# A mixture-of-experts layer on one core: the expert program as a loop, a third block size, and another order of the experts

## The chip, the core and the metric

One core of a Trainium2 chip runs the whole program. TensorE (PE) multiplies, VectorE (DVE), ScalarE (ACT) and GpSimd (POOL) do the element-wise work and start some transfers, and SyncE (SP) starts the loads of weights. The metric is the device time of one execution, in microseconds.

## What is computed

One inference step of two layers, on 384 tokens of width 1024 in fp32: 128 context tokens and 256 latent tokens. A layer is a mixing part (attention, convolution, differential attention and an output projection) and a mixture of experts. The change concerns the experts:

```python
_, top_e = lax.top_k(masked, TOP_K)                 # 2 of 16 experts for each token
gates = ...                                          # their weights, zero for the others
a = jnp.einsum('bld,edf->blef', h, w1)               # 1024 -> 256
g = jnp.einsum('bld,edf->blef', h, w3)               # 1024 -> 256
hid = jax.nn.silu(a) * g * gates[..., None]
return jnp.einsum('blef,efd->bld', hid, w2)          # 256 -> 1024
```

A token goes to two experts, so each layer has 768 rows of work. How they fall on the experts depends on the data. The reference, on its own inputs, gives in layer 0: 225, 186, 105, 91, 60, 27, 26, 23, 11, 5, 5, 2, 2 (three experts without tokens), and in layer 1: 343, 286, 58, 21, 20, 18, 18, 3, 1 (seven without).

## The kernel before

All engines run programs of their own and meet at semaphores. In each layer VectorE computes the routing, ranks the experts by size (largest first), and writes a table `tabu` with, for each rank r, the number of its first block (T_START), of its full blocks (T_FULL) and the kind of its last (T_END). An expert's tokens are cut into full blocks of 128 and a last block, which is "half" where it has at most 64 tokens. SyncE loads the weights of the expert of rank r into one of BUFS = 4 buffers, 2 MB for the up matrices and 1 MB for the down matrix (L397, L402), as soon as the expert four ranks earlier has gone.

A block passes through these steps, each on the engine named:

- GpSimd gathers the tokens of the block (L1633); TensorE transposes them into `xT` (`tokens_T`, L616, eight matmuls), ScalarE copies them out of PSUM (L1005).
- TensorE's up product: a full block has 16 matmuls of 128 x 512 (L629), a half block 32 of 64 x 256, where two strips of 64 columns work at a time (L638).
- ScalarE takes the exponential (L1014), VectorE makes `hid` in four operations (L1508, L1510, L1512, L1515) and raises `hid_ready`.
- TensorE transposes `hid` (`hidden_T_full` L646, `hidden_T_half` L651), ScalarE copies it (L1025).
- TensorE's down product, 8 matmuls (full L659, half L670); ScalarE copies it out (L1041) and stores it to `moe_rows` (L1046), two DMAs a block. After all blocks GpSimd gathers each token's two rows again.

TensorE's order is a software pipeline: up of block i, tokens_T of block i+1, down of block i-1, hidden_T of block i, then the next block. It is written out by hand: the Python loop `for r in range(E)` in the layer loop (`pe.Fori` of L743) calls `stage(L, r, table, end_before)` 16 times, so the program holds 16 copies of all branches. Each stage loads the three numbers of the *next* rank (`expert_table(r + 1)`, loads of L679) between tokens_T and the last down of the previous expert. The sizes steer `If`s (branches of L697, L700, L703, L709, L710, L714, L717, L724); experts without tokens run through their stages by branches alone.

Of the kernel before, what the change touches and what calls it, by code (L numbers as in the profile page):

```python
# [20 lines left out]
ALU = mybir.AluOpType  # L21
# [20 lines left out]
HALF = 64  # L42

# [20 lines left out]
T_FIRST, T_ACTIVE, T_COUNT, T_START, T_LAST, T_NONE, T_END, T_FULL, T_WHO = 0, 1, 2, 3, 19, 20, 21, 37, 53  # L64
# [15 lines left out]
(C_ID, C_SWAP, C_COS, C_SIN, C_MASK, C_LT4, C_NUM, C_TOK, C_PREV, C_ROWS, C_HALF, C_UTRI, C_IOTA) = (  # L80
    0, 128, 256, 512, 768, 832, 848, 880, 892, 1148, 1168, 1176, 1304)
N_KEPT = 1176
N_CONST = 1432
# [70 lines left out]
def hybrid_step_kernel(nc, walls, experts_in, x_in, cond_in, cache_in, bias_in, conv_in, lam_in, lamc_in, gain_in,  # L154
# [7 lines left out]
    with ExitStack() as ctx:  # L162
# [64 lines left out]
        is_half = sb("is_half", [P, COLS], U32)  # L227
# [116 lines left out]
        hid2, silu2 = (v.rearrange("p (j f) -> p j f", j=2) for v in (hid, silu))  # L344
        psA, psB, psC, psD = (psum[:, 0:2, :].rearrange("p a b -> p (a b)"), psum[:, 2, :],
                              psum[:, 4:6, :].rearrange("p a b -> p (a b)"), psum[:, 6, :])
        psD_a, psD_g = (psD.rearrange("p (j v f) -> p j v f", j=2, v=2)[:, :, v, :] for v in range(2))
# [3 lines left out]
        passed = {e: sem(f"passed_{e}") for e in ("sp", "pe", "act", "pool")}  # L351
# [86 lines left out]
        def _(pe):  # L438
# [194 lines left out]
            def up_half_block(L, i, w):  # L633
# [18 lines left out]

            def down_full_block(after, w):
# [10 lines left out]
            def down_half_block(after, w):  # L664
# [10 lines left out]
            def expert_buffer(r):  # L675
                return expert_w[:, r % BUFS * EXPERT:(r % BUFS + 1) * EXPERT]
# [5 lines left out]
            def last_down(L, r, end, after):  # L682

                with pe.If(end > 0):
                    pe.wait_ge(down_in[r % BUFS], (L * (E // BUFS) + r // BUFS + 1) * 16)
                    with pe.If(end > 1):
                        down_half_block(after, expert_buffer(r))
                    with pe.Else():
                        down_full_block(after, expert_buffer(r))
                    stop_here(pe, "pe")  # L690

            def stage(L, r, table, end_before):

                start, full_blocks, end = table
                w = expert_buffer(r)
                pe.wait_ge(up_in[r % BUFS], (L * (E // BUFS) + r // BUFS + 1) * 16)
                with pe.If(full_blocks > 0):  # L697
                    up_full_block(L, start, w)
                with pe.Else():
                    with pe.If(end > 0):  # L700
                        up_half_block(L, start, w)
                    stop_here(pe, "pe")
                with pe.If(end > 0):  # L703
                    tokens_T(L, start + 1)
                    stop_here(pe, "pe")
# [3 lines left out]
                with pe.If(end > 0):  # L709
                    with pe.If(full_blocks > 0):  # L710
                        hidden_T_full(start)
                    with pe.Else():
                        hidden_T_half(start)
                    with pe.If(full_blocks + end > 2):  # L714
                        pe.wait_ge(down_in[r % BUFS], (L * (E // BUFS) + r // BUFS + 1) * 16)
                        stop_here(pe, "pe")
                    with pe.If(full_blocks > 1):  # L717
                        with pe.Fori(1, full_blocks) as j:
                            up_full_block(L, start + j, w)
                            tokens_T(L, start + j + 1)  # L720
                            down_full_block(start + j, w)
                            hidden_T_full(start + j)
                        stop_here(pe, "pe")
                    with pe.If(full_blocks > 0):  # L724
                        with pe.If(end > 1):
                            up_half_block(L, start + full_blocks, w)
                            tokens_T(L, start + full_blocks + 1)
                            down_full_block(start + full_blocks, w)
                            hidden_T_half(start + full_blocks)
                        stop_here(pe, "pe")  # L730
                    stop_here(pe, "pe")
                return following, end
# [10 lines left out]
            with pe.Fori(0, DEPTH) as L:  # L743
# [81 lines left out]
                table, end = expert_table(0), None  # L825
                for r in range(E):
# [952 lines left out]
```

## Time and profile before

| | |
|---|---|
| median of 3 runs | 1068.98 us (1068.83 to 1070.32) |
| profiled execution | 1068.16 us, span 1066.3 us |
| mean granted TensorE clock | 0.886 of full speed |
| PE busy / DVE / ACT / POOL | 800.7 / 345.6 / 213.9 / 123.0 us |
| up products of the experts, layer 0 (first to last start) | 350.51 to 511.54 us |
| up products of the experts, layer 1 (first to last start) | 875.64 to 1006.77 us |
| expert loads | 22 of 2 MB and 22 of 1 MB |
| blocks run | 10 full and 18 half |

Times inside the trace count from the start of the span. TensorE shows as PE (matmuls) and PEld (weight loads); its sequencer, which takes branches, register loads and waits, is written PEq or PEldq. In the chain of waits, "issue" is time for which no releaser shows, so the engine's own sequencer held it.

### The profile page before, as it was taken

The page shows a single profiled execution, that of the slowest core. Times are in us where ns is not written, and L with a number is a line of the kernel's source. Part 1 is how long each engine was busy: PE and PEld are TensorE (multiplying, and loading weights), DVE is VectorE, ACT ScalarE, POOL GpSimd, SP SyncE. Part 2 cuts the span into 40 slices and gives each one's busy share as a digit, 9 for nine tenths or more (in the row PEclk, how much of TensorE's full clock was granted, in tenths as well). Part 3 has the DMA queues.
Part 4 walks back from the last instruction along what each step waited for, and adds up shares of the span by engine and source line. Part 5 has one row for each costly group of instructions (what it writes and reads, how often), then busy time and mean ns, then how long its engine had stood idle before and what let it go on. Part 6 is the DMA issues. An engine that isn't in the chain of part 4 may idle for free.

```text
span 1066.3 us, 14079 instructions
## 1 busy us (share of the span) xinstructions
PE 800.7 (75%) x4044; PEld 514.3 (48%) x4044; DVE 345.6 (32%) x756; ACT 213.9 (20%) x513; POOL 123.0 (12%) x181
## 2 busy tenths in 40 slices
PE   4899998789980797867509999977899528987810
PEld 2675554457860353534208655544577514454500
DVE  1102103842757122111064021046527642221126
ACT  1310003542010122222124000044510001222210
POOL 0310100010120010012044000000001110011021
PEclk9999998999975799989758999989999559998965
DMA  9952493783254977897275422328420368569441
GB/s 379 367 219 87 161 415 136 282 354 118 88 209 177 356 242 271 339 386 285 63 286 220 157 80 79 118 70 322 193 79 11 129 241 340 192 220 349 164 142 63
DMA packets 39840, 223.63 MB, mean 210 GB/s; under 512 B 5008, under 2 KB 5840, under 8 KB 22832
## 3 DMA queue, kind: packets, MB, share of 16 engines
q1 hardware_dynamic: 19008, 155.50, 37.6%
q0 software_dynamic: 12240, 50.22, 13.3%
q10 hardware_dynamic: 8480, 16.33, 4.3%
q8 instruction: 81, 1.33, 0.5%
q14 instruction: 31, 0.25, 0.1%
HBM read 194.70 MB, written 27.33 MB: 208 GB/s over the span
## 4 chain that ended last, share of the span: by engine, by line
PE 60%; DVE 13%; issue 10%; DMA 5%; PEld 5%; ACT 3%; PEldq 2%; POOL 1%; ACTq 1%; POOLq 0%; DVEq 0%; SPq 0%
PE psum L499 18%; PE psum L629 7%; PE psum L638 7%; PE psum L496 6%; PE psum L584 4%; PE psum L670 3%; PE psum L659 3%; PEld psum L584 3%; DMA big<-in_weights 3%; PE psum L616 3%; PE psum L448 2%; PE psum L604 2%; DMA shared<-moe_rows,ridx 1%; DVE mxs L1211 1%; PE psum L462 1%
## 5 line engine op out<-in xcount | busy, mean ns | idle before, releaser
L499 PE MATMUL psum<-big 128*128 128x384 f32 x576 | 190.9, 488 | 2.7 <-issue 2.7
L499 PEld LDWEIGHTS psum<-big 128*128 128x128 f32 x576 | 108.6, 190 | 78.6 <-issue 8.3
L638 PE MATMUL psum<-big,shared 128*64 128x256 f32 x576 | 77.4, 428 | 33.3 <-issue 33.3
L1508 DVE TENSOR_SCALAR shared<-shared 128x128 f32<-128x128 f32 (+1 forms) x28 | 7.0, 251 | 258.1 <-ACT shared L1014 258.1
L584 PE MATMUL psum<-big 128*128 128x256 f32 x384 | 83.9, 380 | 2.0 <-ACT big L951 1.8
L629 PE MATMUL psum<-big,shared 128*128 128x512 f32 x160 | 79.6, 656 | 6.3 <-issue 4.0
L584 PEld LDWEIGHTS psum<-big 128*128 128x128 f32 x384 | 72.6, 190 | 12.9 <-issue 3.2
L638 PEld LDWEIGHTS psum<-big,shared 128*64 128x64 f32 x576 | 51.9, 155 | 54.7 <-issue 41.4
L496 PE MATMUL psum<-big 128*128 128x256 f32 x288 | 68.9, 400 | 7.6 <-DMA big<-in_weights 3.9
L448 PE MATMUL psum<-const,big 128*128 128x128 f32 x160 | 31.4, 308 | 51.4 <-ACT big L841 28.0
L496 PEld LDWEIGHTS psum<-big 128*128 128x128 f32 x288 | 57.1, 201 | 18.1 <-ACT big L848 7.5
L462 PE MATMUL psum<-big,condT 128*32 128x256 f32 x768 | 49.6, 393 | 20.6 <-DMA big<-in_weights 15.8
L448 PEld LDWEIGHTS psum<-const,big 128*128 128x128 f32 x160 | 19.6, 162 | 75.5 <-issue 63.9
L629 PEld LDWEIGHTS psum<-big,shared 128*128 128x128 f32 x160 | 32.8, 210 | 47.5 <-issue 44.5
L616 PE MATMUL psum<-const,shared 128*128 128x128 f32 x240 | 35.2, 292 | 19.4 <-DMA shared<-h_rows,gcol 19.4
L670 PE MATMUL psum<-big,shared 128*64 128x512 f32 x144 | 38.2, 652 | 15.3 <-issue 11.9
L1193 DVE TENSOR_TENSOR wide<-psum,const 128x256 f32<-128x256 f32 x16 | 6.8, 425 | 131.0 <-PE psum L511 131.0
L462 PEld LDWEIGHTS psum<-big,condT 128*32 128x32 f32 x768 | 30.7, 113 | 36.6 <-issue 25.1
L1005 ACT ACTIVATE shared<-psum 128x1024 f32<-128x1024 f32 x30 | 30.7, 1025 | 78.2 <-PE psum L616 77.7
L616 PEld LDWEIGHTS psum<-const,shared 128*128 128x128 f32 x240 | 31.0, 194 | 31.3 <-DMA shared<-h_rows,gcol 19.6
L1630 POOL COPY gcol<-gidx 128x1 uint32 x30 | 5.7, 189 | 293.3 <-PE psum L616 230.7
L920 ACT ACTIVATE big<-psum,mxs 128x384 f32<-128x384 f32 (+1 forms) x72 | 36.1, 507 | 11.6 <-issue 5.9
(217 smaller groups left out, 912.6 us busy)
## 6 DMA issues: line engine op xcount, KB each, us to landing
big<-in_weights SPq DMA_DIRECT2D x80, 1024.0 KB, 6.9
big<-in_experts SPq DMA_DIRECT2D x22, 2048.0 KB, 11.4
big<-in_experts SPq DMA_DIRECT2D x22, 1024.0 KB, 8.6
moe_rows<-ln_b POOLq DMA_DIRECT2D x3, 3584.0 KB, 25.4
moe_rows<-shared ACTq DMA_DIRECT2D x20, 256.0 KB, 5.9
moe_rows<-shared ACTq DMA_DIRECT2D x36, 128.0 KB, 6.8
ln_b<-in_ln POOLq DMA_DIRECT2D x4, 1024.0 KB, 6.3
gate_b<-mod_rows POOLq DMA_DIRECT2D x4, 1024.0 KB, 7.3
```

The costliest lines, as they stand in the source:

```text
L448: ins = pe.transpose(out[:, k * P:(k + 1) * P], src(k), ident)
L462: ins = pe.matmul(out[32 * g:32 * g + 32, :], condT[:, k, :], w[n][:, k, :], start=(k == 0), stop=(k == KC - 1), skip_group_check=True)
L496: ins = pe.matmul(bank(name)[:, 0:256], hT[:, k, part * P:(part + 1) * P], w[piece][:, k, :], start=(k == 0), stop=(k == KC - 1))
L499: ins = pe.matmul(bank(name)[:, 0:T], w[piece][:, k, part * P:(part + 1) * P], hT[:, k, :], start=(k == 0), stop=(k == KC - 1))
L584: ins = pe.matmul(y[:, 256 * n:256 * n + 256], mix[:, k, t * P:(t + 1) * P], w[:, k, :], start=(k == 0), stop=(k == KC - 1), skip_group_ch ...
L616: ins = pe.transpose(psA[:, k * P:(k + 1) * P], xg[b].rearrange("p (a k) -> p a k", k=KC)[:, :, k], ident)
L629: ins = pe.matmul(psD, xT[:, k * P:(k + 1) * P], w[:, 2 * DE * k:2 * DE * k + 2 * DE], start=(k == 0), stop=(k == KC - 1))
L638: ins = pe.matmul(psD[HALF * j:HALF * j + HALF, 0:DE], xT[:, k * P:k * P + HALF], w[:, 2 * DE * k + DE * j:2 * DE * k + DE * j + DE], star ...
L659: ins = pe.matmul(psC[:, 512 * n:512 * n + 512], hidT[:, k * P:(k + 1) * P], w[:, UP + D * k + 512 * n:UP + D * k + 512 * n + 512], start= ...
L670: ins = pe.matmul(psC[HALF * n:HALF * n + HALF, 0:512], hidT[:, HALF * k:HALF * k + HALF], w[:, UP + D * k + 512 * n:UP + D * k + 512 * n ...
L920: ins = act.activation(probs[:, i % 3, m, 0:nk], src, ACT.Exp, bias=mxs[:, i % 3, m:m + 1], accum_out=rsum[:, i % 3, m:m + 1])
L1005: act.activation(xT, psA, copy).then_inc(xT_ready, 1)
```

## The change

It has three parts.

- **A loop.** TensorE's 16 copies of `stage` become a `Fori` of four turns with four stages each, one for each weight buffer; the blocks of an expert become an inner `Fori`. As the rank is now known at run time only, the table is read by four loads with a computed address (`table`: start, kind of the end, blocks, full blocks), at the head of the stage they belong to. The built program of TensorE goes from 10,233 instructions to 5,382; the body of the four-turn loop has about 1,950 of them, some 490 a stage.
- **A third kind of block**, "quarter", for a last block of at most 32 tokens: 32 up matmuls of 32 x 128 in four strips, 8 down matmuls of 32 x 256, a `hid` of 64 columns instead of 128, and four stores of 32 x 256 instead of two. ScalarE and VectorE get one more nested `If` for it. The weights are packed in other units for it, with their sizes unchanged.
- **The order.** The rank of an expert becomes min(2 rank, 2 active - 1 - 2 rank): largest, smallest, second largest, second smallest, and so on. By the counts above the blocks (f full, h half, q quarter) run in layer 0 as ff, q, fh, q, f, q, f, q, h, q, q, q, q and in layer 1 as fff, q, ffq, q, h, q, q, q, q: 10 full, 3 half and 15 quarter blocks.

```diff
--- before.py
+++ after.py
...
-(C_ID, C_SWAP, C_COS, C_SIN, C_MASK, C_LT4, C_NUM, C_TOK, C_PREV, C_ROWS, C_HALF, C_UTRI, C_IOTA) = (
-    0, 128, 256, 512, 768, 832, 848, 880, 892, 1148, 1168, 1176, 1304)
+(C_ID, C_SWAP, C_COS, C_SIN, C_MASK, C_LT4, C_NUM, C_TOK, C_PREV, C_ROWS, C_QUART, C_UTRI, C_IOTA) = (
+    0, 128, 256, 512, 768, 832, 848, 880, 892, 1148, 1168, 1180, 1308)
...
+            def up_quarter_block(L, i, w):
+                pe.wait_ge(xT_ready, i + L + 1)
+                pe.wait_ge(hid_ready, i)
+                for k in range(KC):
+                    for j in range(4):
+                        ins = pe.matmul(psD[QUART * j:QUART * j + QUART, 0:P], xT[:, k * P:k * P + QUART],
+                                        w[:, 2 * DE * k + P * j:2 * DE * k + P * j + P],
+                                        start=(k == 0), stop=(k == KC - 1), skip_group_check=True)
+                ins.then_inc(up_full, 1)
...
+            def hidden_T_quarter(i):
+                pe.wait_ge(hid_ready, i + 1)
+                strips = ident.rearrange("p (k w t) -> p w k t", k=2, w=2)
+                for n in range(2):
+                    ins = pe.matmul(psB[HALF * n:HALF * n + HALF, 0:HALF].rearrange("p (k t) -> p k t", k=2),
+                                    hid[:, 0:HALF], strips[:, n, :, :], start=True, stop=True, skip_group_check=True)
+                ins.then_inc(hidT_full, 1)
...
-            def expert_table(r):
-                load = lambda at, low, high: pe.value_load(tabu[0:1, at + r:at + r + 1], min_val=low, max_val=high)
-                return load(T_START, 1, BLOCKS * DEPTH + 1), load(T_FULL, 0, TILES), load(T_END, 0, 2)
...
+            def down_quarter_block(after, w):
...
+                for k in range(2):
+                    for n in range(4):
+                        ins = pe.matmul(psC[QUART * n:QUART * n + QUART, 0:256], hidT[:, QUART * k:QUART * k + QUART],
+                                        w[:, UP + D * k + 256 * n:UP + D * k + 256 * n + 256],
+                                        start=(k == 0), stop=(k == 1), skip_group_check=True)
+                ins.then_inc(down_full, 1)
...
+            def table(turn, at, low, high):
+                return pe.value_load(tabu[0:1, bass.ds(turn * BUFS + at, 1)], min_val=low, max_val=high)
...
-            def stage(L, r, table, end_before):
-
-                start, full_blocks, end = table
-                w = expert_buffer(r)
...
-                following = expert_table(r + 1) if r < E - 1 else None
-                if r:
-                    last_down(L, r - 1, end_before, start)
...
+            def stage(L, turn, q, end_before):
+
+                loads = L * (E // BUFS) + turn
+                start, end = table(turn, T_START + q, 1, BLOCKS * DEPTH + 1), table(turn, T_END + q, 0, 3)
+                blocks, full_blocks = table(turn, T_BLOCKS + q, 0, TILES), table(turn, T_FULL + q, 0, TILES)
+                w = expert_buffer(q)
+
+                def down_before():
+                    last_down((q - 1) % BUFS, loads + (q > 0), end_before, start)
+
+                pe.wait_ge(up_in[q], loads * 16 + 16)
+                with pe.If(end > 0):
+                    with pe.Fori(0, blocks) as j:
+                        i = start + j
+                        with pe.If(full_blocks - j > 0):
+                            up_full_block(L, i, w)
+                        with pe.Else():
+                            with pe.If(end > 2):
+                                up_quarter_block(L, i, w)
+                            with pe.Else():
+                                up_kind(L, i, w)
+                            stop_here(pe, "pe")
+                        tokens_T(L, i + 1)
+                        with pe.If(j > 0):
+                            pe.wait_ge(down_in[q], loads * 16 + 16)
+                            down_full_block(i, w)
+                        with pe.Else():
+                            down_before()
+                            stop_here(pe, "pe")
+                        with pe.If(full_blocks - j > 0):
+                            hidden_T_full(i)
+                        with pe.Else():
+                            with pe.If(end > 2):
+                                hidden_T_quarter(i)
+                            with pe.Else():
+                                hidden_T_half(i)
+                            stop_here(pe, "pe")
+                        stop_here(pe, "pe")
+                    stop_here(pe, "pe")
+                with pe.Else():
+                    down_before()
+                    stop_here(pe, "pe")
+                return end
...
-                table, end = expert_table(0), None
-                for r in range(E):
-                    table, end = stage(L, r, table, end)
+                with pe.Fori(0, E // BUFS) as turn:
+                    end = table(turn, T_END - 1, 0, 3)
+                    for q in range(BUFS):
+                        end = stage(L, turn, q, end)
+                end = pe.value_load(tabu[0:1, T_END + E - 1:T_END + E], min_val=0, max_val=3)
...
-                    with act.If(half_block > 0):
-                        stored(512, 2)
-                    with act.Else():
-                        stored(D, 1)
+                    by_kind(kind, lambda: stored(D, 1), lambda: stored(512, 2), lambda: stored(256, 4))
...
-                link(tt(grid(0, E, 6), cols(tokens, 6),
-                        const[:, C_HALF:C_HALF + 6].rearrange("p (u j) -> p u j", u=1).broadcast_to([P, E, 6]), ALU.is_gt))
-                link(dve.tensor_reduce(halves, grid(0, E, 6), AX.X, ALU.add))
+                link(tt(grid(0, E, 12), cols(tokens, 12),
+                        const[:, C_QUART:C_QUART + 12].rearrange("p (u j) -> p u j", u=1).broadcast_to([P, E, 12]), ALU.is_gt))
+                link(dve.tensor_reduce(quarts, grid(0, E, 12), AX.X, ALU.add))
...
+                link(ts(grid(1, 1, E), quarts.rearrange("p (u e) -> p u e", u=1), 0.0, None, ALU.is_gt))
+                link(dve.tensor_reduce(tab[:, T_ACTIVE:T_ACTIVE + 1], pair[:, 1, 0:E], AX.X, ALU.add))
+                link(ts(st[:, 6:7], tab[:, T_ACTIVE:T_ACTIVE + 1], 2.0, -1.0, ALU.mult, ALU.add))
...
+                link(ts(key, rank, -2.0, st[:, 6:7], ALU.mult, ALU.add))
+                link(stt(rank, rank, 2.0, key, ALU.mult, ALU.min))
...
-                    with dve.If(half_block > 0):
-                        gated(hid[:, 0:P], silu[:, 0:P], psD[:, 0:P], psD[:, P:2 * P])
+                    with dve.If(block > 1):
+                        gated(1)
                     with dve.Else():
-                        gated(hid2, silu2, psD_a, psD_g)
+                        with dve.If(block > 0):
+                            gated(2)
+                        with dve.Else():
+                            gated(4)
...
-    up = np.stack([w1.reshape(DEPTH, E, P, KC, 2, P), w3.reshape(DEPTH, E, P, KC, 2, P)], axis=5)
+    up = np.stack([w1.reshape(DEPTH, E, P, KC, 4, DE // 4), w3.reshape(DEPTH, E, P, KC, 4, DE // 4)], axis=5)
```

Three places show what moves. First TensorE before, in the middle of the stage of rank 1: from the end of tokens_T of the next block, over the head of the previous expert's last down product, to hidden_T (`tabu` is the table, ISA stands for register instructions, `hid_ready` is VectorE's signal that `hid` is written):

```order
550 L703 UNCONDITIONAL_BRANCH
551 L679 TENSOR_LOAD tabu
552 L679 ISA x2
553 L679 TENSOR_LOAD tabu
554 L679 ISA x2
555 L679 TENSOR_LOAD tabu
556 L679 ISA x2
557 L684 COMPARE_AND_BRANCH
558 L686 COMPARE_AND_BRANCH [waits down_in0]
...
567 L710 COMPARE_AND_BRANCH
568 L644 REGISTER_ALU
569 L646 MATMUL psum<-const,shared 128x128 [waits hid_ready]
```

The three loads of the table stand ahead of the down product and of hidden_T's wait. And the end of a stage (its hidden_T for a half block that ends an expert), with the head of the next one's up product:

```order
523 L651 MATMUL psum<-const,shared 128x128 [waits hid_ready]
524 L725 UNCONDITIONAL_BRANCH
525 L724 UNCONDITIONAL_BRANCH
526 L709 UNCONDITIONAL_BRANCH
527 L697 COMPARE_AND_BRANCH [waits up_in1]
528 L626 ISA
529 L629 MATMUL psum<-big,shared 128x512 [waits hid_ready,xT_ready]
```

After hidden_T only branches stand ahead of the next up product; the table's loads lie ahead of hidden_T. Now the head of a stage with the change; ahead of these rows stand hidden_T of the expert before (L657, L668 or L662, each waiting for `hid_ready`) and the end of the inner loop over its blocks:

```order
524 L709 ISA
525 L709 TENSOR_LOAD tabu
526 L709 ISA x3
527 L709 TENSOR_LOAD tabu
528 L709 ISA x3
529 L709 TENSOR_LOAD tabu
530 L709 ISA x3
531 L709 TENSOR_LOAD tabu
532 L709 ISA x2
533 L736 COMPARE_AND_BRANCH [waits up_in1]
534 L737 UNCONDITIONAL_BRANCH
```

The table's loads, four now with a further register instruction each for the address, stand behind hidden_T of the expert before and ahead of the branches to the next up product.

The third place is on ScalarE, the output of a half block before (down product copied, then stored):

```order
286 L1040 ISA [waits down_full]
287 L1041 ACTIVATE shared<-psum 128x512 [waits yo_out2]
288 L1046 ISA [waits yo_ready]
289 L1046 DMA moe_rows<-shared 64x512
290 L1046 ISA
291 L1046 DMA moe_rows<-shared 64x512
```

and of a quarter block now:

```order
300 L1081 ISA [waits down_full]
301 L1082 ACTIVATE shared<-psum 128x256 [waits yo_out2]
302 L1087 ISA [waits yo_ready]
303 L1087 DMA moe_rows<-shared 32x256
304 L1087 ISA
305 L1087 DMA moe_rows<-shared 32x256
306 L1087 ISA
307 L1087 DMA moe_rows<-shared 32x256
308 L1087 ISA
309 L1087 DMA moe_rows<-shared 32x256
```

A block of up to 32 tokens has four store DMAs in place of two, of a quarter of the rows' bytes each instead of half.

## Rows read from the trace of the kernel before

**Rows 1.** Busy time in stretches (columns: us, PE, PEld, DVE, ACT, POOL, PEclk, DMA share, GB/s).
```profile
459.30:465.60 6.30, 6.29 (x33) 3.79 (x33) 0.00 (x0) 0.00 (x0) 0.00 (x0) 0.57 1.04 430
469.90:473.50 3.60, 3.60 (x33) 2.61 (x33) 0.00 (x0) 0.28 (x1) 0.00 (x0) 1.00 0.82 271
455.00:490.00 35.00, 23.51 (x148) 14.04 (x147) 5.26 (x12) 7.37 (x14) 3.56 (x7) 0.90 0.96 392
```
**Rows 2.** Chain of waits in order of time, layer 0 (start us, us, what).
```profile
350.51 9.63 PE psum L629 x16
...
364.92 8.80 PE psum L629 x16
...
423.31 4.38 issue
...
455.02 4.29 issue
459.31 6.35 PE psum L638 x32
...
468.88 0.99 issue
469.88 3.67 PE psum L638 x32
...
511.54 5.36 PE psum L638 x32
```
**Rows 3.** The same chain in layer 1.
```profile
875.64 9.89 PE psum L629 x16
...
915.55 7.10 PE psum L629 x16
...
927.26 7.11 PE psum L629 x16
...
986.84 2.35 issue
...
998.77 3.67 PE psum L638 x32
...
1006.77 3.67 PE psum L638 x32
```
**Rows 4.** Timeline, one full block: its up product, and the operation that ends its `hid`.
```profile
398.99 7.03 PE L629 MATMUL psum<-big,shared 128*128 128x512 f32 x16
...
409.05 0.42 DVE L1515 TENSOR_TENSOR shared<-shared,psum 128x256 f32<-128x256 f32 x1
```
**Rows 5.** Timeline of VectorE, the half block whose up product starts at 998.77 us.
```profile
1003.05 0.95 DVE L1510 RECIPROCAL shared<-shared 128x128 f32<-128x128 f32 x1
...
1004.36 0.29 DVE L1515 TENSOR_TENSOR shared<-shared,psum 128x128 f32<-128x128 f32 x1
```
**Rows 6.** TensorE's sequencer, L679, 997 to 1004 us (min/median/max ns, first and last start).
```profile
L679 PEldq TENSOR_LOAD <-tabu x3: 300/301/308, 1001.4 to 1002.7; - x3
L679 PEldq FUSED_REGOPS  x3: 146/146/151, 1001.7 to 1003.1; - x3
```
**Rows 7.** Lines L710 (TensorE's sequencer) and L1515 (VectorE), 384 to 390 us.
```profile
L710 PEldq COMPARE_BRANCH  x2: 65/120/176, 385.2 to 389.3; - x2
L1515 DVE TENSOR_TENSOR shared<-shared,psum x1: 420/420/420, 388.8 to 388.8; 128x256 f32<-128x256 f32 x1
```
**Rows 8.** TensorE's sequencer: branches of L697 (420 to 495 us) and of L743 (all).
```profile
L697 PEldq COMPARE_BRANCH  x7: 208/218/4070, 424.1 to 487.2; - x7
L743 PEldq COMPARE_BRANCH  x2: 76/3189/6302, 540.6 to 1062.0; - x2
```
**Rows 9.** The page, part 3: the queue that loads instructions (packets, MB, share).
```profile
q8 instruction: 81, 1.33, 0.5%
```
**Rows 10.** Timeline of TensorE, 64 matmuls in four strips of 32 columns, in the mixing part.
```profile
224.65 3.66 PE L462 MATMUL psum<-big,condT 128*32 128x256 f32 x64 [0.55 <-issue]
```
**Rows 11.** Timeline of VectorE: one of the small operations of the routing chain.
```profile
326.01 0.17 DVE L1420 SCALAR_TENSOR_TENSOR rt<-const,rt 128x16 f32<-128x16 f32 x1
```

More of the change, by code:

```diff
@@ L42 @@
 HALF = 64
+QUART = 32
 BLOCKS = (2 * T - E) // P + E
@@ L343, in hybrid_step_kernel @@
         ps_mod1T = psum[:, 6, :].rearrange("p (v c r) -> p v c r", v=2, c=2)
-        hid2, silu2 = (v.rearrange("p (j f) -> p j f", j=2) for v in (hid, silu))
+        hid_u, silu_u = (v.rearrange("p (u f) -> p u f", u=4) for v in (hid, silu))
         psA, psB, psC, psD = (psum[:, 0:2, :].rearrange("p a b -> p (a b)"), psum[:, 2, :],
                               psum[:, 4:6, :].rearrange("p a b -> p (a b)"), psum[:, 6, :])
-        psD_a, psD_g = (psD.rearrange("p (j v f) -> p j v f", j=2, v=2)[:, :, v, :] for v in range(2))
-        passed = {e: sem(f"passed_{e}") for e in ("sp", "pe", "act", "pool")}
+        psD_a, psD_g = (psD.rearrange("p (u v f) -> p u v f", u=4, v=2)[:, :, v, :] for v in range(2))
+        passed = {e: sem(f"passed_{e}") for e in ("sp", "pe", "act", "pool", "dve")}
         def stop_here(eng, name):
@@ L684, in last_down, with expert_buffer @@
+            def expert_buffer(q):
+                return expert_w[:, q * EXPERT:(q + 1) * EXPERT]
+            def table(turn, at, low, high):
+                return pe.value_load(tabu[0:1, bass.ds(turn * BUFS + at, 1)], min_val=low, max_val=high)
+            def last_down(q, loads, end, after):
                 with pe.If(end > 0):
-                    pe.wait_ge(down_in[r % BUFS], (L * (E // BUFS) + r // BUFS + 1) * 16)
-                    with pe.If(end > 1):
-                        down_half_block(after, expert_buffer(r))
+                    pe.wait_ge(down_in[q], loads * 16)
+                    with pe.If(end > 2):
+                        down_quarter_block(after, expert_buffer(q))
@@ L725, in stage @@
                         with pe.If(end > 1):
[L726 to L729, printed above, removed]
+                            down_kind(after, expert_buffer(q))
+                        with pe.Else():
+                            down_full_block(after, expert_buffer(q))
                         stop_here(pe, "pe")
@@ L731, in stage @@
                     stop_here(pe, "pe")
-                return following, end
+            def stage(L, turn, q, end_before):
[27 more added lines that the diff above has]
+                        with pe.Else():
+                            with pe.If(end > 2):
+                                hidden_T_quarter(i)
[4 more added lines that the diff above has]
+                    stop_here(pe, "pe")
+                with pe.Else():
+                    down_before()
+                    stop_here(pe, "pe")
+                return end
@@ L1007, in block_kind, with by_kind, up_exps, exps_of @@
                 def block_kind(j):
-                    return act.value_load(is_half[0:1, bass.ds(j, 1)], min_val=0, max_val=1)
-                def up_exps(i, half_block):
-                    def exps_of(to, a):
+                    return act.value_load(kind_of[0:1, bass.ds(j, 1)], min_val=0, max_val=2)
+                def by_kind(kind, full, half, quarter):
+                    with act.If(kind > 1):
+                        quarter()
+                    with act.Else():
+                        with act.If(kind > 0):
+                            half()
+                        with act.Else():
+                            full()
+                        stop_here(act, "act")
+                def up_exps(i, kind):
+                    def exps_of(u):
                         act.wait_ge(up_full, i + 1)
                         act.wait_ge(hid_ready, i)
-                        act.activation(to, a, ACT.Exp, scale=-1.0).then_inc(up_exp, 1)
-                    with act.If(half_block > 0):
-                        exps_of(silu[:, 0:P], psD[:, 0:P])
-                    with act.Else():
-                        exps_of(silu2, psD_a)
-                def hidden_out(i, half_block):
+                        act.activation(silu_u[:, 0:u, :], psD_a[:, 0:u, :], ACT.Exp, scale=-1.0).then_inc(up_exp, 1)
+                    by_kind(kind, lambda: exps_of(4), lambda: exps_of(2), lambda: exps_of(1))
+                def hidden_out(i, kind):
                     def copied(n):
```

111 lines of the change are left out of this document (40 added, 71 removed).

## The prediction

> **What bounds the kernel now.** I read the chain of waits first, in the two stretches in which the experts run; outside them the change touches only some operations of VectorE. From the first up product to the last the chain runs from 350.51 to 511.54 us in layer 0 and from 875.64 to 1006.77 in layer 1 [rows 2, 3], 161.0 and 131.1 us. It is made almost wholly of TensorE's matmuls and of "issue", the time in which TensorE's own sequencer held it. The transfers are near their limit in places (DMA share 0.96 at 392 GB/s, [rows 1]), but none releases an up product there; 3 MB an expert at that rate is 8.0 us. So the question is what TensorE's sequencer does between two blocks.
>
> Three things are to be seen. First, an expert of one half block takes 998.77 to 1006.77, 8.0 us, where nothing disturbs it [rows 3]. Its `hid` is written at 1004.65 [rows 5], 5.9 us after the up product's start, and the next up product starts 2.1 us later. The three loads of the table start at 1001.4 to 1002.7 [rows 6], under the up product (to 1002.44), and cost nothing. Second, the sequencer doesn't run past hidden_T while `hid` is missing: of L710's two branches in [rows 7] one starts at 385.2, ahead of hidden_T, the other at 389.3, just behind the end of L1515 at 389.2. What stands behind hidden_T starts when `hid` is there, and not before. Third, seven gaps of "issue" over 2 us (the first 423.31 4.38, the last 986.84 2.35, together 25.4 us) where 0.99 is usual [rows 2, 3]: 18.4 us too many. They are long branches: L697's run from 208 to 4070 ns [rows 8]. The queue that loads instructions moved 81 packets, 1.33 MB [rows 9]; two layers of 10,233 instructions would make that 65 bytes each, so all of TensorE's program is fetched once a layer, and I take the long branches as jumps to code that isn't there yet.
>
> **The change, part by part.**
>
> *Loads behind hidden_T.* Starts of loads are 0.65 us apart (three from 1001.4 to 1002.7, [rows 6]); four make 2.6 us, and four more address operations, at 146 ns as the register operations beside them, 0.5. All of it now lies between `hid` and the next up product: 2.1 + 3.1 = 5.2 us at each change of expert. Bounds: 1.2 us, if loads could run back to back at 0.30, and 5 us, if a computed address costs another 0.5. There are 12 such changes in layer 0 and 8 in layer 1.
>
> *Quarter blocks.* No row has 32 matmuls of 32 x 128. The nearest are 64 matmuls in four strips of 32 with 256 columns, 3.66 us [rows 10], so 1.83 for 32; 0.9 is the lower end, if half the columns took half the time. I take 1.83, since the weights are loaded as often. That is 1.84 less than a half block's 3.67; VectorE's reciprocal, 0.95 us on 128 columns [rows 5], loses some 0.4 on 64. The additional branches of three nested `If`s give 0.4 back. `hid` is there 5.9 - 1.84 - 0.4 + 0.4 = 4.1 us after the start, the stage takes 4.1 + 5.2 = **9.3 us** (8.4 to 10.2) for 8.0 before. The shorter down product lies beside the wait for `hid` and is worth nothing.
>
> *Other stages.* A half block that ends an expert: 5.9 + 5.2 = 11.1. A full one: up start 398.99 to `hid` at 409.47 [rows 4] is 10.5, with 5.2 it is **15.7**. A full block inside an expert took 915.55 to 927.26, 11.7 [rows 3]; the inner loop's end and three branches add 0.8: 12.5. The first block takes 14.4 (350.51 to 364.92, [rows 2]), in either layer. From the first to the last up start, then: layer 0 has 14.4, three ends of full blocks, one 12.5, two 11.1 and seven quarters, 161.3 us for 161.0; layer 1 has 14.4, one end, three 12.5, one 11.1 and six quarters, 134.5 for 131.1. **+3.7 us**, in which the seven gaps are already gone.
>
> *The clock.* After the gap of 4.29 us the next up product takes 6.35 us at a granted 0.57, after one of 0.99 it takes 3.67 at 1.00 [rows 1, 2]. With 5.2 us behind every `hid`, each change of expert has a gap like the long ones, so the sums above, made at full clock, lack the return from 1.2 to 2.4 GHz 20 times. A full block pays 8.80 - 7.10 = 1.7 [rows 2, 3], four times; a half block 1.7 to 2.7, say 2.0, twice; a quarter up to 1.83, if all of its up product is at half clock, say 1.5, 14 times. **+31.8** (0, if the clock holds, to 37).
>
> *Code.* The loop's body is 1,950 instructions, eight packets of 256, and must come in once a layer: 18.4 us over some 37 packets passed before (22 stages of 430) is 0.5 each, **+8** for 16. At the end of a turn the program jumps back; five such jumps are ahead of the last block (three and two). Where the code is no longer there a jump costs up to the 6.3 us of L743 [rows 8], which ends the layer's loop; where it is, nothing. I take the half, **+16** (0 to 31).
>
> *The rest.* VectorE's routing has five operations more a layer at 0.17 to 0.2 us [rows 11], and two on twice the columns at 0.1 more: 1.2 each, **+2.4**, on the path, as the first gather waits for it. ScalarE's four stores for two lie beside the 9.3 us stage. The new order costs nothing by itself: 3 MB in 8.0 us is less than any stage. The last down product waits for an idle stage's loads, about what its shorter block saves.
>
> The sum: 3.7 + 31.8 + 8 + 16 + 2.4 = 61.9. Against the profiled execution's 1068.16 (0.8 below the median) that is **1130 us**, with 1105 to 1155 as this case's own range.
>
> **A rule beside it.** The long branches and L743's 6.3 us [rows 8] are all that the trace shows of code that is missing. The Trainium skill, "Runtime: NRT & Kernel Launch", section "Instruction fetch mechanics", gives TensorE room for 2048 instructions in blocks of 256, which this loop would just fit into; but it also says that a taken branch whose target isn't in "the current 2-page window" forces a fetch of the target page. No row here has a jump back of eight blocks. By the first the five jumps are free and the time is 1114; by the second it is the first rival.
>
> **The rivals.**
>
> *Code is fetched at every jump.* Then the long branches stay (18.4 us, that the +3.7 leaves out), and besides the five jumps back of the outer loop there are six of the inner one, of a few hundred instructions; at 4 us, as L697's longest, 11 make 44. Instead of 8 + 16 it is 62: 1168 us. For it: L697's branches skip one product's code and cost up to 4 us. Against: four of those seven cost about 0.2.
>
> *The clock holds or comes back at once.* A quarter stage has less work than a half one, but the gaps could be cut shorter by down products still running: then the 31.8 goes, 1098 us. Against it: the down product that runs beside the wait is the shorter one now.
>
> *The loads lie beside the wait.* This one ends on the other side. If the sequencer could pass hidden_T and read the table while VectorE works on `hid`, the 20 x 3.1 us go, the gaps are those of 0.99 and about half of the clock's term goes: 1130 - 62 - 16 = 1052 us. It decides once more than the whole 62 us are hidden or not there. Loads of a computed address that were back to back would get 20 x 1.4 of it. For it: matmuls are queued behind a wait of their own elsewhere. Against it: [rows 7].
>
> *It is the same.* Gaps gone, quarters at 8.4, clock and jumps free: 3.7 - 12 + 2.4 + 8 leaves 1070.
>
> **Chances.** 0.2% (2 us) is about what a measurement of this kernel tells from no change. The forecast has 0.56, code at every jump 0.20, the clock's rival 0.12; all three are slower. The loads hidden have 0.09, no change 0.03. The range takes in the first three with the bounds of their costs, 1085 to 1170.
>
> **What would show it.** Right: up products of 32 matmuls of 32 x 128 near 1.8 us, or near 3.6 where they follow a gap; 4.5 to 5 us of "issue" ahead of almost every first up product of an expert; four loads 0.7 us apart there, starting behind `hid`; the seven long branches gone, and the instruction queue's packets halved. Packets not halved, and long branches at the loop's ends: the first rival. Up products at 1.00 behind such gaps: the second. The prediction is wrong at its root if `hid` and the next up product are no more than 3 us apart, or if the loads start ahead of `hid`.

## The result, and the profile after

| | before | changed kernel |
|---|---|---|
| median | 1068.9 us (1065.51 to 1070.32, 4 runs) | 1148.8 us (1142.24 to 1153.5, 4 runs) |
| ratio | | 1.0748, 95% interval 1.0687 to 1.0809 |
| profiled execution: span | 1066.3 us | 1140.4 us |
| mean granted TensorE clock | 0.886 | 0.847 |
| PE busy | 800.7 us | 783.1 us |
| up products, first to last start, layer 0 | 161.0 us | 197.9 us |
| the same, layer 1 | 131.1 us | 167.2 us |

The change makes the kernel slower, by 80 us between the medians and by 74.1 us between the two spans: 36.9 in layer 0's experts, 36.1 in layer 1's, and 1.1 by all else. TensorE is busy for 18 us less. What grew is the time between its instructions. The chain of waits of the changed kernel, from a half block's `hid` over three quarter blocks (the third left out) to the first block of the next turn of the loop (start us, us, what):

```profile
506.24 0.33 PE psum L662
506.57 5.03 issue
511.59 3.64 PE psum L649 x64
515.23 1.31 PE psum L617 x8
516.54 1.87 PE psum L689 x8
518.41 0.11 PE psum L668 x4
518.52 5.35 issue
523.87 3.64 PE psum L649 x64
...
541.60 0.27 PE psum L668 x4
541.87 9.62 issue
551.49 0.60 PE psum L649 x5
```

L649 is the quarter block's up product, L617 the transposes, L689 and L700 down products, L662 and L668 hidden_T. They answer to [rows 3], where a half block took 8.0 us: a quarter block takes 12.3 (511.59 to 523.87), 5 of them "issue" behind hidden_T, and 9.6 us of "issue" at the end of a turn. What TensorE's sequencer does there (min/median/max ns, first and last start; L709 are the table's loads from 517 to 523.5 us, L860 the end of the four-turn loop and L737 that of the inner one, over the whole execution):

```profile
L709 PEldq FUSED_REGOPS  x8: 46/101/175, 519.7 to 522.6; - x8
L709 PEldq TENSOR_LOAD <-tabu x4: 297/306/338, 519.8 to 522.2; - x4
...
L860 PEldq COMPARE_BRANCH  x8: 76/3661/6496, 428.7 to 1135.7; - x8
...
L737 PEldq COMPARE_BRANCH  x28: 73/78/224, 367.3 to 1089.1; - x28
```

Four loads start within 2.4 us, 0.8 apart, and occupy the sequencer from 519.7 to 522.8. The outer loop's jump back costs up to 6.5 us, the inner one's never more than 0.22. Two up products of quarter blocks, the first behind a gap of 5 us, the second behind one of 2.8 (columns as in [rows 1]):

```profile
511.60:515.20 3.60, 3.60 (x65) 3.22 (x65) 0.00 (x0) 0.00 (x0) 0.00 (x0) 0.50 1.07 422
421.90:423.90 2.00, 1.95 (x64) 1.72 (x64) 0.00 (x0) 0.28 (x1) 0.00 (x0) 1.00 0.73 284
```

At a granted 1.00 (2.4 GHz) the product takes 1.95 us, at 0.50 (1.2 GHz) 3.64. And the queue that loads instructions, which answers to [rows 9], hasn't moved less, although the program is half as long:

```profile
q8 instruction: 83, 1.36, 0.5%
```

### The profile page after: what moved, and what is told of

The parts are those of the page before. It is cut to its first block, busy times and chain, and to the rows that moved or that the text cites. A ratio compares the mean times of both kernels' runs of the same rounds, so it can differ in the third digit from the quotient of the medians.

```text
span 1140.4 us, 15961 instructions
## 1 busy us (share of the span) xinstructions
PE 783.1 (69%) x4689; PEld 521.4 (46%) x4690; DVE 340.1 (30%) x766; ACT 208.6 (18%) x513; POOL 122.2 (11%) x181
## 4 chain that ended last, share of the span: by engine, by line
PE 53%; issue 17%; DVE 13%; DMA 5%; PEld 4%; ACT 3%; PEldq 2%; ACTq 1%; POOL 1%; POOLq 0%; DVEq 0%; SPq 0%
PE psum L500 17%; PE psum L630 7%; PE psum L497 6%; PE psum L649 4%; PE psum L585 4%; PE psum L678 3%; PEld psum L585 3%; DMA big<-in_weights 3%; PE psum L617 3%; PE psum L449 2%; PE psum L605 2%; PE psum L639 1%; DVE shared L1555 1%; DMA shared<-moe_rows,ridx 1%; PE psum L700 1%
## 5 line engine op out<-in xcount | busy, mean ns | idle before, releaser
L1553 DVE TENSOR_SCALAR shared<-shared 128x64 f32<-128x64 f32 (+2 forms) x28 | 6.5, 234 | 339.0 <-ACT shared L1061 339.0
L649 PE MATMUL psum<-big,shared 128*32 128x128 f32 x960 | 49.7, 392 | 77.6 <-issue 77.6
L630 PE MATMUL psum<-big,shared 128*128 128x512 f32 x160 | 83.1, 680 | 24.7 <-issue 24.7
L649 PEld LDWEIGHTS psum<-big,shared 128*32 128x32 f32 x960 | 44.4, 161 | 80.3 <-issue 80.3
L449 PE MATMUL psum<-const,big 128*128 128x128 f32 x160 | 31.2, 307 | 52.3 <-ACT big L878 28.5
L617 PE MATMUL psum<-const,shared 128*128 128x128 f32 x240 | 39.3, 316 | 20.5 <-DMA shared<-h_rows,gcol 19.1
L617 PEld LDWEIGHTS psum<-const,shared 128*128 128x128 f32 x240 | 34.5, 198 | 31.7 <-DMA shared<-h_rows,gcol 19.4
L1061 ACT ACTIVATE shared<-psum 128x64 f32<-128x64 f32 (+2 forms) x28 | 8.0, 286 | 203.6 <-PE psum L630 88.6
```

What stands on the lines that cost most here:

```text
L449: ins = pe.transpose(out[:, k * P:(k + 1) * P], src(k), ident)
L617: ins = pe.transpose(psA[:, k * P:(k + 1) * P], xg[b].rearrange("p (a k) -> p a k", k=KC)[:, :, k], ident)
L630: ins = pe.matmul(psD, xT[:, k * P:(k + 1) * P], w[:, 2 * DE * k:2 * DE * k + 2 * DE], start=(k == 0), stop=(k == KC - 1))
L649: ins = pe.matmul(psD[QUART * j:QUART * j + QUART, 0:P], xT[:, k * P:k * P + QUART], w[:, 2 * DE * k + P * j:2 * DE * k + P * j + P], star ...
```

## The experiments

The theory at first: the loss is made by the table's loads behind hidden_T, by the slow clock behind the gaps that they make, and by the jumps back; the smaller blocks are a gain.

**The loop without the other two parts.** Blocks of up to 32 tokens run as half blocks, in order of size.

```diff
-                link(ts(st[:, 6:7], tab[:, T_ACTIVE:T_ACTIVE + 1], 2.0, -1.0, ALU.mult, ALU.add))
...
-                link(ts(key, rank, -2.0, st[:, 6:7], ALU.mult, ALU.add))
-                link(stt(rank, rank, 2.0, key, ALU.mult, ALU.min))
...
+                link(ts(kind, kind, 1.0, None, ALU.min))
```

> The loop as it is, with blocks of up to 32 tokens run as half blocks and the experts in order of size again. Theory (the loop's table loads behind hidden_T, the slow clock after them and the jumps back make the loss; the smaller blocks are a gain): the quarter blocks' gain is missing, some 1.7 us for each of 15 blocks, so 1155 to 1180 us. Rival A (the smaller blocks or the new order make a good part of the loss, by twice as many matmul instructions and branches): 1125 us or less.

Measured: 1174.23 us, ratio 1.1015 (1.0909 to 1.1121). The loop makes the whole loss and more. (Its body still holds the quarter blocks' code, which doesn't run here.)

**Quarter blocks and new order without the loop.** Sixteen copies of a stage as before, with nested `If`s for the third kind.

```diff
...
-                with pe.Fori(0, E // BUFS) as turn:
-                    end = table(turn, T_END - 1, 0, 3)
-                    for q in range(BUFS):
-                        end = stage(L, turn, q, end)
-                end = pe.value_load(tabu[0:1, T_END + E - 1:T_END + E], min_val=0, max_val=3)
+                table, end = expert_table(0), None
+                for r in range(E):
+                    table, end = stage(L, r, table, end)
```

> No loop: 16 copies of the stage as before, with the table loads ahead of the down product; quarter blocks and the new order kept. Theory: no loads behind hidden_T, no jumps back, shorter blocks: 1035 to 1062 us, with long branches as before, since the program is longer still. Rival A (the smaller blocks or the order cost): 1080 us or more.

Measured: 1164.09 us, ratio 1.0925 (1.0819 to 1.1031). The theory falls: with no loop, and with the loads ahead of the down product, it is as slow. The chain shows why: gaps in the middle of one up product, where nothing is waited for.

```profile
508.54 1.92 PE psum L649 x28
510.46 3.06 issue
513.53 2.35 PE psum L649 x36
...
523.05 1.25 PE psum L649 x34
524.30 4.19 issue
528.49 1.93 PE psum L649 x30
```

Its program has 15,446 instructions, and 121 packets were loaded: twice 60 packets of 256.

**The loads moved back ahead of the down product**, in the loop, with registers that carry them over the jump.

```diff
...
                 def down_before():
+                    expert_table(turn, q + 1)
                     last_down((q - 1) % BUFS, loads + (q > 0), end_before, start)
...
```

> The changed kernel with the loads of the next expert's table moved ahead of the last down product, as they stood before, carried in registers over the jump. Theory: the 3 us behind hidden_T go at each of 20 changes of expert, and the gaps with them, so part of the slow clock: 1075 to 1100 us. Rival B (TensorE's sequencer is the bound between the up product and hidden_T as well, so that it doesn't matter where the loads stand): 1130 to 1150 us.

Measured: 1170.36 us, ratio 1.0985 (1.0879 to 1.1091). Slower still, and 103 packets of code for 83, since the loop's body, 2,025 instructions for 1,953, now touches nine packets of 256 where it had touched eight; so the size of the loss can't be put down to the loads. The chain tells what the loads do there:

```profile
537.14 1.16 PE psum L617 x8
538.29 2.87 issue
541.16 1.94 PE psum L700 x16
543.09 0.41 PE psum L668 x4
543.51 1.26 issue
544.77 3.64 PE psum L649 x63
```

Behind hidden_T only 1.3 us are left, but the down product now stands 2.9 us behind the loads. With so short an up product there is no time under which they could hide.

**Keeping TensorE at work in the gap**: five more matmuls behind each expert's last hidden_T, which nothing reads.

```diff
+                for _ in range(5):
+                    pe.matmul(psum[:, 7, :], ident, const[:, 0:512], start=True, stop=True, skip_group_check=True)
...
+                    keep_warm()
```

> The changed kernel with five more matmuls of 128 x 512 (ten passes, 4.3 us at full clock), whose result nothing reads, behind each expert's last hidden_T: TensorE works while its sequencer loads the table. Theory (the gap halves the clock, which makes some 28 us): up products of quarter blocks at 1.95 us in place of 3.64, 1115 to 1130 us. Rival C (the slow up products lie beside another wait, or the added matmuls hold up the next block): 1143 us or more.

Measured: 1166.26 us, ratio 1.0958 (1.0851 to 1.1066). Quarter blocks' up products took 1.95 us, as expected, but this body too was longer (103 packets), and the jumps back waited longer (4.6 to 7.0 us for 3.6 to 6.5). Inconclusive for the time.

The runs had one thing in common, packets of code, so there was a new theory, **D: TensorE pays for the code that it passes, run or not.**

**Code that never runs.** The kernel before, with the quarter blocks' branches in its program and every small block a half block, in order of size (the unrolled stage of the second experiment, with the edit of the first).

> The kernel before (16 copies, experts in order of size, only full and half blocks run), with the code of the quarter blocks in TensorE's program but never reached: 15,446 instructions for 10,233. Theory D, new after the first runs (what TensorE's program costs is the code that it passes, run or not, in packets of 256 instructions; each packet more than the engine can hide costs 2 us or more): 40 packets more for both layers, so 1140 to 1190 us. Rival (code that is branched over costs nothing, the run of unroll_q lost its time by the quarter blocks themselves): 1066 to 1080 us.

Measured: 1208.41 us, ratio 1.1328 (1.1248 to 1.1409): 141 us for 5,213 instructions that no run reaches, 40 packets in two layers, 3.5 us each. The chain has an expert of one half block every 16 us where it had 8 to 10.5:

```profile
482.28 5.17 issue
487.45 5.23 PE psum L639 x32
...
496.79 8.03 issue
504.82 5.08 PE psum L639 x32
...
513.62 7.78 issue
521.40 5.33 PE psum L639 x32
```

In the trace's records of the queue that loads instructions 18 packets begin over 87.6 us (420.3 to 508.0), one every 5.2 us, and a stage of 756 instructions needs 2.95 of them: 15.2 us, an estimate to set beside the 16. This pace goes with the loads of weights (DMA share 0.76 there); where the program only branches over the last experts' code and no weights move (1155.5 to 1196 us, share 0.12), 13 packets begin 3.3 us apart. The run differs from the kernel before in ScalarE's and VectorE's third branch and in the weights' units as well; the run with hint and packed loads below has all of these too and takes 1073.95 us, so they don't make the 141. The unrolled kernel with quarter blocks that do run was 44 us faster than this one on the same program (the order differs too), so the smaller blocks are a gain.

**Less code.** The kernel before, without what a rank can't reach: sorted by size, rank r has at most 768/(r+1) tokens.

```diff
+            def may_be(r):
+
+                most = 2 * T // (r + 1)
+                return most > HALF, most > P
...
+                    if several:
+                        with pe.If(full_blocks + end > 2):
```

> The kernel before without code that a rank can't reach: in order of size, rank r has at most 768/(r+1) tokens, so ranks from 5 on have one block and ranks from 11 on no full one. TensorE's program has 7,416 instructions for 10,233, what runs is the same. Theory D: the seven long branches and the slow up products behind them go, 18 and 11 us: 1035 to 1052 us. Rival (those gaps come from elsewhere): 1063 to 1072 us.

Measured: **1039.76 us**, ratio 0.975 (0.9719 to 0.978), faster than both kernels with the same work done. The seven long gaps of [rows 2, 3] became two in the stretches of the up products, and from 439.3 to 462.6 us small experts follow each other in 7.4 to 8.5 us:

```profile
447.75 3.60 PE psum L638 x32
451.36 1.09 PE psum L616 x8
...
454.76 0.43 issue
455.20 3.67 PE psum L638 x32
...
462.59 3.67 PE psum L638 x32
...
472.26 20.85 DMA big<-in_experts
...
493.47 3.67 PE psum L638 x32
```

Behind them the chain runs over a load of weights, 20.85 us; from 440 to 495 us the DMA share is 1.00, at 407 GB/s. With less code the loads of weights look like the next limit there, which no run tests.

**Less code, with quarter blocks.**

```diff
-                        with pe.Else():
-                            hidden_T_half(start)
+                        with pe.Else():
+                            by_end(end, lambda: hidden_T_half(start), lambda: hidden_T_quarter(start))
```

> The same pruned program with the quarter blocks, 11,045 instructions, order of size. Theory D: packets of code as before (43 a layer for 40), shorter blocks: 1045 to 1075 us, above the pruned kernel without quarter blocks by 5 us or more. Rival A' (the smaller blocks are a gain whatever the code is): below the pruned kernel.

Measured: 1090.66 us, ratio 1.0211 (1.0179 to 1.0243): more than expected, with 87 packets for the pruned kernel's 59. In unrolled code the third kind costs more than it gives.

**A branch hint for the loop.** The changed kernel, with one instruction at the head of the body that names the jump back.

```diff
-                with pe.Fori(0, E // BUFS) as turn:
+                with nc.Fori(0, E // BUFS, engines=bass.OrderedEngineSet([pe.engine]), hint_back_edge=True) as turn:
```

```profile
q8 instruction: 43, 0.70, 0.2%
```

```profile
L860 PEldq BRANCH_PREFETCH_HINT  x8: 36/42/55, 350.7 to 1080.6; - x8
...
L860 PEldq COMPARE_BRANCH  x8: 89/234/238, 430.6 to 1097.2; - x8
```

The jump costs 0.23 us. And the code isn't merely asked for in time, it isn't loaded again: outside the loop the program has 3,430 instructions, 27 packets in two layers; 43 less 27 is 16, eight for each layer's loop. Without the hint there are 40 more, over the six turns behind a jump back, and they don't fall evenly: those turns loaded 2, 9 and 8 packets in layer 0 and 9, 1 and 9 in layer 1. The queue line of the changed kernel from 428.7 to 487.7 us, and from there to 542.7, the second turn and the third:

```profile
q8 instruction: 2, 0.03, 0.2%
...
q8 instruction: 9, 0.15, 1.2%
```

So four of the six later turns loaded the body again, and two next to nothing; why those two didn't stays open. All six jumps took 3.6 us or more.

**Hint, and one load for four.** Start, end and the numbers of blocks in one word, taken apart by shifts.

```diff
+                word = table(turn, T_PACK + q, 1, 4095)
+                start, end = pe.snap(word & 63, min_val=1, max_val=63), pe.snap(word >> 10, min_val=0, max_val=3)
+                blocks = pe.snap((word >> 8) & 3, min_val=0, max_val=3)
+                full_blocks = pe.snap((word >> 6) & 3, min_val=0, max_val=3)
```

> The changed kernel with the branch hint (its code comes in once a layer, so nothing is confounded with code any more) and with one load a stage in place of four: start, end, blocks and full blocks packed in one number and taken apart by shifts and masks, which costs VectorE three small operations a layer. Theory L (the loads behind hidden_T are on the path): three of four loads at 0.76 us less some 0.5 us for the shifts, 1.8 us at 20 changes of expert, and some up products back at full clock: 1065 to 1082 us, against 1115 with the hint alone. Rival B (the sequencer has the time anyway): 1105 us or more.

Measured: 1073.95 us, ratio 1.0044 (1.0013 to 1.0075), 43 packets. Theory L holds: 41 us less than the hint alone, 20 changes of expert at 2 us. A quarter stage now takes 9.1 us (from 496.24 to 505.36, or from there to 514.78 with the longer gap at a turn's end):

```profile
502.10 3.26 issue
505.36 1.95 PE psum L649 x64
...
507.56 1.15 PE psum L617 x8
508.71 1.00 PE psum L700 x16
509.71 0.30 PE psum L668 x4
510.01 4.77 issue
```

**Hint, and TensorE kept at work.** The five matmuls again.

> The changed kernel with the branch hint and the five added matmuls of 128 x 512 behind each expert's last hidden_T; now the longer body can't cost packets (about 2,030 instructions). Theory (the slow clock behind the gaps costs): quarter blocks' up products at 1.95 us for 3.64, less the issuing of the added matmuls, 0.5 us at each change: 1088 to 1105 us. Rival C (the slow up products lie beside other waits, or the added matmuls hold up the next block): 1110 us or more.

Measured: 1159.25 us, ratio 1.087 (1.0807 to 1.0934). The body has about 2,030 instructions but begins some 17 behind a packet's start, so against the expectation it touches nine packets, and 99 were loaded, (99 - 27) / 8 = 9 in each turn. The up products ran in 1.95 us, and what was added took more than that gave: the code (gaps of 5.08 and 6.04 us behind the added matmuls, at 504.12 and 558.38) and perhaps the matmuls themselves, 4.5 us each time in the chain; the run doesn't part the two. What the clock costs by itself stays open.

**Hint, loop alone.** The edit of the first experiment.

> The loop with the branch hint, blocks of up to 32 tokens run as half blocks, order of size. Theory: the quarter blocks are a gain of some 1.7 us each, as between the two kernels without the hint (1174 and 1149): 1133 to 1150 us. Rival A: 1118 us or less.

Measured: 1147.01 us, ratio 1.0746 (1.0698 to 1.0795), also 43 packets: 32 us above the hint with quarter blocks and new order, 2.1 for each of 15 blocks.

**The order alone**, in the kernel before.

```diff
+                link(ts(key, rank, -2.0, st[:, 6:7], ALU.mult, ALU.add))
+                link(stt(rank, rank, 2.0, key, ALU.mult, ALU.min))
```

> The kernel before with the new order of the experts alone. Theory: five small operations of VectorE a layer, 2 us in all, and nothing else, since no up product waits for a transfer of weights in either order; the long branches fall on other stages: 1064 to 1076 us. Rival E (the order costs, since the code of the paths for several blocks is passed at other places, or gains by smoother transfers): outside 1060 to 1080 us.

Measured: 1066.63 us, ratio 0.9989 (0.9958 to 1.0019). Nothing, as expected.

## Why the prediction was right, and where it was off

The forecast was 1130 us within 1085 to 1170; it came to 1148.8. The sign and the main mechanisms hold; the term for code failed, and one price was right by luck.

*Loads behind hidden_T*: right, and the largest loss. Forecast were loads 0.65 us apart and 0.13 for an address, together 0.78; they are 0.8 apart. Three of four taken away gave 41 us, part of it by the clock (mean 0.848 with four loads, 0.865 with one). But the reason was only half of it: put ahead of the down product they cost 2.9 us there, so it is their number, beside a short up product, more than their place.

*Quarter blocks*: 1.83 us forecast for the up product, 1.95 measured. That was luck. The prediction halved the 3.66 us of [rows 10], as if the product had 32 matmuls for the 64 there, and held that half the columns save nothing. But the trace shows two matmuls for each in the code, so the product has 64 as well (L649 x64); half the columns took 0.53 of the time, and the reason given, that weights are loaded as often, failed. (The 32 and 8 matmuls of a quarter block in the section on the change are the code's, the counts for full and half blocks the trace's.) For a stage at full clock 9.3 us were forecast; in the run with the hint one stage without a slow up product took 516.61 to 526.21, 9.6:

```profile
513.35 3.27 issue
516.61 1.95 PE psum L649 x64
...
521.26 4.95 issue
526.21 3.64 PE psum L649 x64
```

*The clock*: a quarter's up product was to lose 1.5 us behind a gap and loses 1.7 (3.64 for 1.95), at most changes of expert. Over the 20 up products behind a change the chain has 27.9 us more than at full clock (7.10 us for a full block, 3.67 for a half, 1.95 for a quarter), against the 31.8 forecast: right in size. What the kernel would gain without the slow clock was not measured; both attempts changed the amount of code as well.

*The order*: nothing, as forecast.

*Code*: the step that failed is the sentence that the body must come in once a layer, and with it the term "+16 (0 to 31)" for the jumps back, which took each jump at half its price, as if the code were there every other time. It never was: the five jumps ahead of the last block took 4.37, 3.67, 3.63, 6.50 and 3.66 us, 21.8 in all, and in four of six later turns the whole body came in again. Changed kernel against hint is 34 us between the medians (by the two ratios 0.0316 x 1068, also 34), beyond the upper end of the term; between the two profiled executions it is 23.3 us (spans 1140.4 and 1117.1), and there "issue" at the five ends of turns makes up for it, 51.5 us without the hint and 28.5 with it. What the packets inside the turns cost by themselves isn't shown.

Taken without that term the sum was 61.9 - 16 = 45.9 us, and the run with the hint lies 46 us above before (0.0432 x 1067.5). So close an agreement is chance: some 8 us of first packets are in the sum that the trace doesn't show as a wait, and 2 us of loads ahead of each layer's first block ("351.53 2.08 issue" in the chain) are not.

*The rivals.* "Code is fetched at every jump" is true of the outer loop and false of the inner one (0.22 us at most). Both of the signs that the prediction named for it, packets not halved and long branches at the loop's ends, came; the measured 1148.8 us lie midway between the forecast of 1130 and this rival's 1168, in a range that was drawn to hold both. "The clock holds" is refuted by the stretch at 0.50, "the loads lie beside the wait" by 5 us of "issue" behind hidden_T. "It is the same" is what the run with hint and packed loads came to, 0.4% slower than before.

What the prediction had no place for: the kernel before was itself bound by code in its small experts. The prediction read its gaps as seven accidents worth 18 us, and its 8.0 us as a stage that nothing disturbs; with less code the same stage takes 7.2 (970.01 to 977.25). By theory D, as an estimate: at the 5.2 us between packets in the run with dead code, a stage of 430 instructions, 1.7 packets, takes some 9 us, and [rows 2, 3] have 8 to 10.5. Without the code no rank can reach it is 28 us faster, with code that nobody runs 141 us slower.

The Trainium skill ("Runtime: NRT & Kernel Launch", section "Instruction fetch mechanics") has both halves: room for 2048 instructions in blocks of 256, and a fetch at a taken branch whose target isn't in the current window. The loop of eight packets shows the second without the hint (83 packets, although two of the six later turns loaded next to nothing) and the first with it (43); with nine packets touched the hint saves nothing of that kind (99). The page also calls the cost of crossing a block "mostly hidden"; 141 us for 40 packets differ, and the measurement decides.

## What to carry to other kernels

Count the instructions that a sequencer passes between two waits, run or branched over, as you count the bytes of a transfer: here 256 of TensorE's came in about 5 us apart beside the loads of weights and 3.3 where none moved. Take out branches that can't be reached before adding faster ones; in these runs a loop saved code only where its body stayed within eight packets and its jump back carried a hint. And where each small step reads a table, pack it into one load.

## What the runs showed of the hardware

- A loop of TensorE that touches eight packets of 256 instructions was loaded again in four of six later turns without a branch hint (83 packets in all) and never with it (43), and its jump back went from 3.6 to 6.5 us to 0.23.
- What counted was the packets that the loop touches: a body of some 2,030 instructions, fewer than eight packets hold, began behind a packet's start, touched nine and was loaded in all eight turns in spite of the hint (99 packets).
- Code that is branched over costs time: 141 us for 40 packets that nothing runs, 3.5 us each, in a program whose small experts waited for code already.
- Packets of code came in 5.2 us apart at a DMA share of 0.76 and 3.3 us apart at 0.12.
- A register load from SBUF holds TensorE's sequencer for 0.31 us and, with its address and bounds, for 0.76 to 0.8.
